# The head of an expert layer in another order: query steps of the first panel first, the first four experts weighed between steps ten and eleven, tile 1's turned copies on ScalarE

## The chip, the cores and the metric

The kernel runs as one program on one core of a Trainium2 chip. A core has five engines that run their own instruction streams and meet at semaphores: TensorE (PE in the profile, PEld its weight loads), VectorE (DVE), ScalarE (ACT), GpSimd (POOL) and SyncE (SP); 16 DMA engines move the data. The metric is the device time of one execution in microseconds (us).

## The reference

The program computes two blocks of two layers each on 256 tokens of width 1024. Only the second half of each layer of the second block matters here, a layer of product-key experts ("peer"), which comes twice:

```python
def peer(h, w_query, sub_keys, expert_u, expert_v):
    q = (hf @ w_query).reshape(T, PEER_HEADS, 2, PEER_HALF)
    scores = jnp.einsum("thpd,hpnd->thpn", q, sub_keys).astype(jnp.float32)
    top_v, top_i = lax.top_k(scores, PEER_TOPK)
    ...
    best_v, best_pos = lax.top_k(cand_v, PEER_TOPK)
    expert_idx = jnp.take_along_axis(cand_i, best_pos, axis=-1)
    gates = jax.nn.softmax(best_v, axis=-1).astype(h.dtype)
    ...
        a = jax.nn.gelu(jnp.einsum("td,thkd->thk", xc["h"], u))
        return jnp.einsum("thk,thkd->td", xc["g"] * a, vv)
```

There are 8 heads with 16 experts each per token, from 16,384 experts; a head's query has two halves of 128, each scored against 128 keys. Every expert has a row u (dotted with the token) and a row v (added with the weight), 1024 float32 numbers each.

## The kernel before

`experts(...)` builds one expert layer and is called twice. The 256 tokens are two tiles of 128 (t = 0, 1). A unit is one head of one tile: 16 units, 16 experts each, 256 experts i = 0 to 255 in all, where expert i means one expert row per token of the tile.

**Query steps.** A step is a pair (c, t): column block c of 128 of the query weights (16 of them, two per head) times tile t, written by `project_step` into a PSUM bank as q transposed; ScalarE copies it out (`move_queries`), TensorE multiplies it with the keys (`score`), ScalarE copies the scores out (`move_scores`). The list `steps` holds the order: (0..7, t 0), (0..7, t 1), then 8..15 likewise. A panel of the weights has four column blocks: panel 0 lies in the slot of the ring whose halves are "p0a", "p0b", panel 1 in "p1a", "p1b". `EARLY` = 12 steps run ahead of the first weighing, and alternate between the banks `first` and `fourth` (`apart`); `first` is later the sum of tile 0, so from then on all steps share `fourth`, and `ahead` says for which earlier copy a step has to wait.

**Gathers.** GpSimd issues one indirect DMA per expert i, 128 rows of u and v together (2048 numbers each). The places are taken in turn from a list of 12 names, u_first, spare, out0a, out0b, out1a, out1b, shared, extra, mod, xn, p0a, p0b; after the 24th gather p1a and p1b come in. Gather i waits for the place's last user to be weighed (`v_used`). p0a, gather 10's place, opens when the steps up to `q_done` = PH + 4 = 12 are done, since step twelve is the last that reads panel 0. mod and xn, gathers 8 and 9, open when tile 1 is normalised and copied to PSUM.

**Dots and weights.** VectorE makes one dot product per expert (`unit`), with its choice of the next units' experts cut into sixteen pieces between them (`choose_beside`); `scores_for` says how many moved scores a choice waits for. Four dots make a group: ScalarE takes Gelu of them (`weights`), VectorE multiplies by the gates (`weigh`, at the second expert of the next group), ScalarE makes four diagonal matrices of the weights, TensorE adds diagonal times v row into the tile's sum (`weighted`).

**The turn.** Ahead of the steps TensorE turns the normalised tile (`transposes`) in two halves of 128 x 512 and they are copied to `h2T`: the first by ScalarE (`take_turned`), the second by VectorE (at the end of `normalise`). Then ScalarE copies the tile to PSUM for the dots (`copy_h2`). Tile 1's root comes from `square(1, 1)` and `spread(1)` on ScalarE.

The lists of every engine's work are written out by hand at the end of `vector`, `scalar` and `tensor`.

## Time and profile before

| what | value |
|---|---|
| median of 3 runs | 2357.69 us (2357.37 to 2359.58) |
| profiled execution | 2355.64 us, span 2354.0 us |
| busy: TensorE, VectorE, ScalarE, GpSimd | 90%, 68%, 34%, 24% of the span |
| gathered rows (queue q0) | 587.24 MB of 772.80 MB, 60.5% of the DMA engines' span |
| mean granted TensorE clock | 0.966 |

The span runs from the first to the last instruction; the profiled execution's own time has 1.64 us around it. Times in the rows are counted from the span's start. The first expert layer's head lies at 820 to 905 us, the second's at 1660 to 1750 us. A timeline row gives start, duration, engine, line of the kernel, operation, what is written and read, the count, and in brackets the idle time before it and who ended it. MB are 10^6 bytes.

### The profile page before, as it was taken

What the parts mean: (1) busy time and instruction counts of PE and PEld (TensorE: products, weight loads), DVE (VectorE), ACT (ScalarE), POOL (GpSimd) and SP (SyncE); (2) the same over time, 40 slices, a digit from 0 to 9 for tenths busy, and PEclk for the clock granted to TensorE, in tenths of its full rate; (3) what the DMA queues carried; (4) which work ended last, traced back from release to release, by engine and by line L of the source; (5) the groups of instructions that cost most, each with busy time, mean ns of one, the idle gap of its engine ahead of it and who ended that gap; (6) DMA issues with size and microseconds to landing.
All of it is one profiled execution on the core that took longest, in us unless ns stands there. A gap on an engine that the chain in (4) does not pass through costs nothing.

```text
span 2354.0 us, 25057 instructions
## 1 busy us (share of the span) xinstructions
PE 2107.6 (90%) x8878; PEld 1365.8 (58%) x8878; DVE 1600.3 (68%) x3314; ACT 806.8 (34%) x1745; POOL 565.9 (24%) x611
## 2 busy tenths in 40 slices
PE   8899999999999999997788778999999986887877
PEld 6688877889888665553333333687665542333333
DVE  7688955688967477765776675556586577667755
ACT  5644454544455322222122212455232212221222
POOL 1000010000003024333333333002133433333431
PEclk9999999999999999999999999999999999999889
DMA  8188933588854579999999999854699999999997
GB/s 289 73 306 320 354 115 116 191 317 320 324 179 143 203 267 415 421 421 422 421 421 421 422 421 421 340 197 158 233 382 421 421 421 422 421 421 421 421 421 303
DMA packets 161355, 772.80 MB, mean 328 GB/s; under 512 B 12983, under 2 KB 13367, under 8 KB 89566
## 3 DMA queue, kind: packets, MB, share of 16 engines
q0 software_dynamic: 80640, 587.24, 60.5%
q1 hardware_dynamic: 80606, 184.17, 21.9%
q8 instruction: 61, 1.00, 0.2%
q14 instruction: 48, 0.39, 0.0%
HBM read 770.27 MB, written 1.10 MB: 328 GB/s over the span
## 4 chain that ended last, share of the span: by engine, by line
PE 28%; DMA 28%; DVE 5%; issue 1%; ACT 1%; POOL 0%; another core or an unknown queue 0%; DVEq 0%; POOLq 0%; ACTq 0%
DMA ring<-in_experts_uv_dram,experts_at 16%; PE experts_first L3179 9%; PE experts_fourth L3179 8%; DMA experts_v_slot<-in_experts_uv_dram,experts_at 8%; DMA experts_spare<-in_experts_uv_dram,experts_at 5%; PE experts_fourth L3160 2%; PE mix_sums L233 2%; PE mix_sums L234 1%; PE mix_sums L235 1%; PE experts_first L3133 1%; PE experts_second L3133 1%; DVE ring L2845 1%; PE experts_first L3160 1%; ACT experts_diagonal L3030 1%; DVE experts_v_slot L2845 1%
## 5 line engine op out<-in xcount | busy, mean ns | idle before, releaser
L3030 ACT ACTIVATE experts_diagonal<-ident,experts_weight 128x128 f32<-128x128 f32 x488 | 155.9, 390 | 630.9 <-DVE experts_weight L2900 621.6
L2646 POOL DMA_INDIRECT ring<-in_experts_uv_dram,experts_at x248 | 234.3, 945 | 365.8 <-PE experts_first L3179 192.2
L3179 PE MATMUL experts_first<-ring,experts_diagonal 128*128 128x512 f32 x560 | 266.4, 625 | 48.8 <-ACT experts_diagonal L3030 48.8
L228 DVE TENSOR_TENSOR early_w_lo<-ring,early_w_hi 128x1024 fp32r<-128x1024 f32 x196 | 245.0, 1261 | 95.5 <-ACT early_w_hi L2296 53.4
L3179 PE MATMUL experts_fourth<-ring,experts_diagonal 128*128 128x512 f32 x432 | 214.1, 646 | 47.7 <-ACT experts_diagonal L3030 47.7
L2845 DVE CUSTOM_DVE_ANT_0 ring<-ring,experts_third 128x1024 f32<-128x1024 f32 x140 | 170.5, 1218 | 103.2 <-DMA ring<-in_experts_uv_dram,experts_at 102.2
L3179 PEld LDWEIGHTS experts_first<-ring,experts_diagonal 128*128 128x128 f32 x560 | 109.4, 200 | 187.5 <-issue 126.8
L3179 PE MATMUL experts_fourth<-experts_v_slot,experts_diagonal 128*128 128x512 f32 x368 | 181.7, 639 | 35.1 <-ACT experts_diagonal L3030 32.7
L2845 DVE CUSTOM_DVE_ANT_0 ring<-ring,experts_second 128x1024 f32<-128x1024 f32 x108 | 131.8, 1220 | 89.4 <-DMA ring<-in_experts_uv_dram,experts_at 88.3
L3179 PEld LDWEIGHTS experts_fourth<-ring,experts_diagonal 128*128 128x128 f32 x432 | 87.6, 207 | 170.8 <-issue 111.4
L2845 DVE CUSTOM_DVE_ANT_0 experts_v_slot<-experts_v_slot,experts_second 128x1024 f32<-128x1024 f32 x92 | 112.3, 1220 | 85.0 <-DMA experts_v_slot<-in_experts_uv_dram,experts_at 84.9
L3179 PEld LDWEIGHTS experts_fourth<-experts_v_slot,experts_diagonal 128*128 128x128 f32 x368 | 73.7, 205 | 140.9 <-issue 87.8
L2646 POOL DMA_INDIRECT experts_v_slot<-in_experts_uv_dram,experts_at x118 | 111.6, 946 | 174.0 <-PE experts_fourth L3179 128.4
L233 PE MATMUL mlp_hid<-mix_hT_hi,early_w_hi 128*128 128x256 f32 x512 | 145.5, 284 | 3.9 <-DVE early_w_lo L228 2.0
L235 PE MATMUL mlp_hid<-mix_hT_hi,early_w_lo 128*128 128x256 f32 x512 | 144.8, 283 | 0.0
L234 PE MATMUL mlp_hid<-mix_hT_lo,early_w_hi 128*128 128x256 f32 x512 | 144.8, 283 | 0.0
L678 POOL DMA_DIRECT2D mlp_ada_rows<-in_ada_turned_dram x48 | 25.7, 536 | 458.1 <-DVE mlp_turn_sums L824 308.2
L824 DVE CUSTOM_DVE_ANT_0 mlp_ada_rows<-mlp_ada_rows,mlp_c_row 128x1024 f32<-128x1024 f32 x96 | 117.1, 1220 | 24.1 <-DMA mlp_ada_rows<-in_ada_turned_dram 24.1
L3025 ACT ACTIVATE experts_dots<-experts_dots 128x4 f32<-128x4 f32 x122 | 25.1, 205 | 286.7 <-DVE experts_dots L2845 286.6
L228 DVE TENSOR_TENSOR late_w_lo<-ring,late_w_hi 128x1024 fp32r<-128x1024 f32 (+1 forms) x49 | 66.2, 1358 | 55.4 <-ACT late_w_hi L2296 55.4
L233 PEld LDWEIGHTS mlp_hid<-mix_hT_hi,early_w_hi 128*128 128x128 f32 x512 | 98.0, 191 | 6.5 <-issue 2.5
L234 PEld LDWEIGHTS mlp_hid<-mix_hT_lo,early_w_hi 128*128 128x128 f32 x512 | 98.0, 191 | 1.7
(554 smaller groups left out, 4700.1 us busy)
## 6 DMA issues: line engine op xcount, KB each, us to landing
mlp_ada_rows<-in_ada_turned_dram POOLq DMA_DIRECT2D x48, 1024.0 KB, 8.5
ring<-in_w_in_dram SPq DMA_DIRECT2D x19, 2048.0 KB, 8.3
ring<-in_mlp_w_in_dram SPq DMA_DIRECT2D x16, 2048.0 KB, 11.6
ring<-in_mlp_w_out_dram SPq DMA_DIRECT2D x16, 2048.0 KB, 10.6
ring<-in_gla_w_in_dram SPq DMA_DIRECT2D x6, 2048.0 KB, 9.1
ring<-in_w_out_dram SPq DMA_DIRECT2D x4, 2048.0 KB, 7.7
ring<-in_w_query_dram SPq DMA_DIRECT2D x4, 2048.0 KB, 8.1
experts_v_slot<-in_w_query_dram SPq DMA_DIRECT2D x4, 2048.0 KB, 13.0
```

The costliest lines, as they stand in the source:

```text
L228: return dve.tensor_tensor(out_lo, a, hi.bitcast(F32), ALU.subtract)
L233: pe.matmul(out, at(lhs.hi), to(rhs.hi), start=start, stop=False, **more)
L234: pe.matmul(out, at(lhs.hi), to(rhs.lo), start=False, stop=False, **more)
L235: return pe.matmul(out, at(lhs.lo), to(rhs.hi), start=False, stop=stop, **more)
L678: pool.dma_start(ada_rows[:, slot, :, :], src).then_inc(ada_in[slot], 16)
L824: dve.tensor_tensor_reduce(a, a, c_row[:], 1.0, 0.0, ALU.mult, ALU.add, turn_sums[:, step:step + 1]).then_inc(summed, 1)
L2646: pool.indirect_dma_start(pair(i), None, rows, bass.IndirectOffsetOnAxis(ap=at[:, n, j:j + 1], axis=0)).then_inc(pair_in[slot[i]], 16)
L2845: dve.tensor_tensor_reduce(u_row(i), u_row(i), h2_ps[n // PH], 1.0, 0.0, ALU.mult, ALU.add, dots[:, n, j:j + 1]).then_inc(dots_done, 1)
L3030: act.activation(diagonal[:, i % TOPK, :], K.ident[:], ACT.Copy, scale=weight[:, n, i % TOPK:i % TOPK + 1]).then_inc(diagonal_ready, 1)
L3133: mm = pe.matmul(made[t][:, n, :], yT[:, k, t * P:(t + 1) * P], ring_view(K, out_panels[n] % SLOTS)[:, k, :], start=k == 0, stop=k == KC - 1)
L3160: mm = pe.matmul(apart(s)[:, 0, cut(t)], query_panel(c // 4)[:, k, c % 4 * P:(c % 4 + 1) * P], h2T[:, k, cut(t)], start=k == 0, stop=k == ...
L3179: mm = pe.matmul(y[n // PH][:, b, :], diagonal[:, j, :], v_row(i)[:, b * HALF:(b + 1) * HALF], start=n % PH == 0 and j == 0, stop=False, s ...
```

## The change

`steps` starts with (0..5, t 0), (0..3, t 1), (6, 7, t 0), (4..7, t 1), so that panel 0 has been read after ten steps, and gather 10 waits for ten (`FIRST_PANEL`). The bank `first` serves steps up to the tenth. Between steps ten and eleven TensorE scores step ten, waits for that score's move and weighs experts 0 to 3 (`weighted(0, 0)`); ScalarE has their Gelu and diagonals there (`first_weights`), VectorE multiplies by the gates one expert sooner. Units 2 and 3 wait for 12 moved scores instead of 8. On ScalarE `square(1, 1)` and `spread(1)` move ahead of the copies of steps 2 and 3, and the second half of tile 1's turn is ScalarE's instead of VectorE's.

```diff
-    steps = [(c, t) for first in (0, PH) for t in range(T) for c in range(first, first + PH)]
+    FIRST_PANEL = 10
+    steps = [(c, t) for t, some in ((0, range(6)), (1, range(4)), (0, range(6, PH)), (1, range(4, PH))) for c in some]
+    steps += [(c, t) for t in range(T) for c in range(PH, 2 * PH)]
...
     def apart(s):
-        return first if s < EARLY and s % 2 else fourth
+        return first if s < FIRST_PANEL and s % 2 else fourth
 
     def ahead(s):
 
-        return max(s - 2 if s <= EARLY else s - 1, -1) + 1
+        return max(s - 2 if s <= FIRST_PANEL else s - 1, -1) + 1
...
-        return {0: 2, 1: 4, 2: 8, 4: T * PH + 4, 6: T * PH + PH, 8: T * PH + PH}.get(n, len(steps))
+        return {0: 2, 1: 4, 2: EARLY, 4: T * PH + 4, 6: T * PH + PH, 8: T * PH + PH}.get(n, len(steps))
...
-        pool.wait_ge(q_done, PH + 4)
+        pool.wait_ge(q_done, FIRST_PANEL)
...
-            dve.wait_ge(turned, 2 * t + 2)
-            dve.tensor_copy(halves(h2T, 2 * t + 1),
-                            turn[t][:, 1, :].rearrange("p (k n) -> p k n", k=4)).then_inc(dve_moved, 1)
+            if t == 0:
+                dve.wait_ge(turned, 2)
+                dve.tensor_copy(halves(h2T, 1),
+                                turn[0][:, 1, :].rearrange("p (k n) -> p k n", k=4)).then_inc(dve_moved, 1)
...
-                if j % GROUP == 1 and i // GROUP > weighed[0] and i not in SINGLES:
+                if (j % GROUP == 1 or i == GROUP) and i // GROUP > weighed[0] and i not in SINGLES:
                     weigh(i // GROUP - 1)
...
+        def first_weights():
+            act.wait_ge(dots_done, GROUP)
+            some = dots[:, 0, 0:GROUP]
+            act.activation(some, some, ACT.Gelu_apprx_tanh).then_inc(gelu_done, 1)
+            act.wait_ge(weight_done, 1)
+            for i in range(GROUP):
+                act.activation(diagonal[:, i, :], K.ident[:], ACT.Copy,
+                               scale=weight[:, 0, i:i + 1]).then_inc(diagonal_ready, 1)
+
         def weights(n):
...
+                if g == 0:
+                    move_queries(late[0])
+                    continue
...
         for s in range(6, EARLY):
+            if s == FIRST_PANEL:
+                move_scores(s - 1)
+                first_weights()
             move_queries(s)
-            move_scores(s - 1)
+            if s != FIRST_PANEL:
+                move_scores(s - 1)
         move_scores(EARLY - 1)
...
         for s in range(6, EARLY):
+            if s == FIRST_PANEL:
+                score(s - 1)
+                pe.wait_ge(scores_moved, s)
+                weighted(0, 0)
             project_step(s)
-            score(s - 1)
+            if s != FIRST_PANEL:
+                score(s - 1)
         score(EARLY - 1)
```

TensorE, from the tenth step to experts 4 to 7 of the first expert layer, before the change. A row with `h2T` is a step, one with `keysT` a score, one with `diagonal` the weighing of an expert (two matmuls of 128 x 512 each).

```order
L3160 MATMUL experts_first<-experts_h2T,ring 128x128 x8
L3171 MATMUL experts_fourth<-keysT,experts_q 128x128
L3171 MATMUL experts_first<-keysT,experts_q 128x128
L3160 MATMUL experts_fourth<-experts_h2T,ring 128x128 x8
L3179 MATMUL experts_first<-experts_u_first,experts_diagonal 128x512 x2
L3179 MATMUL experts_first<-experts_spare,experts_diagonal 128x512 x2
L3179 MATMUL experts_first<-ring,experts_diagonal 128x512 x4
L3171 MATMUL experts_fourth<-keysT,experts_q 128x128
L3160 MATMUL experts_fourth<-experts_h2T,ring 128x128 x8
L3179 MATMUL experts_first<-ring,experts_diagonal 128x512 x4
```

The same engine and place after the change:

```order
L3183 MATMUL experts_first<-experts_h2T,ring 128x128 x8
L3194 MATMUL experts_fourth<-keysT,experts_q 128x128
L3194 MATMUL experts_first<-keysT,experts_q 128x128
L3202 MATMUL experts_first<-experts_u_first,experts_diagonal 128x512 x2
L3202 MATMUL experts_first<-experts_spare,experts_diagonal 128x512 x2
L3202 MATMUL experts_first<-ring,experts_diagonal 128x512 x4
L3183 MATMUL experts_fourth<-experts_h2T,ring 128x128 x16
L3194 MATMUL experts_fourth<-keysT,experts_q 128x128 x2
L3183 MATMUL experts_fourth<-experts_h2T,ring 128x128 x8
L3194 MATMUL experts_fourth<-keysT,experts_q 128x128
L3183 MATMUL experts_fourth<-experts_h2T,ring 128x128 x8
L3202 MATMUL experts_first<-ring,experts_diagonal 128x512 x4
```

Before, one score and one step stand between the weighing of experts 0 to 3 (the first eight matmuls with `diagonal`) and of experts 4 to 7; after, four steps and three scores stand there, and all of them write `fourth`.

ScalarE, from behind the square of tile 1's first half to the copy of tile 1's turned half, before. A row with `q<-` is the copy of a step (`move_queries`), one with `scores<-` that of a score:

```order
L3004 ACTIVATE experts_q<-experts_fourth 128x128
L3004 ACTIVATE experts_q<-experts_first 128x128
L3011 ACTIVATE scores<-experts_fourth 128x128
L3011 ACTIVATE scores<-experts_first 128x128
L2980 ACTIVATE experts_second,experts_ssq<-x 128x512
L2986 ACTIVATE experts_std<-experts_ssq,experts_base 128x1
L3016 ACT_TABLE_LOAD
L3016 ACTIVATE experts_e,experts_total<-experts_best,experts_shift 128x16
L3004 ACTIVATE experts_q<-experts_fourth 128x128
L3004 ACTIVATE experts_q<-experts_first 128x128
L3011 ACTIVATE scores<-experts_fourth 128x128
L2991 ACTIVATE experts_h2T<-experts_second 128x4x128
```

And after, from the squares on:

```order
L2983 ACTIVATE experts_second,experts_ssq<-x 128x512 x2
L2989 ACTIVATE experts_std<-experts_ssq,experts_base 128x1
L3009 ACTIVATE experts_q<-experts_fourth 128x128
L3009 ACTIVATE experts_q<-experts_first 128x128
L3016 ACTIVATE scores<-experts_fourth 128x128
L3016 ACTIVATE scores<-experts_first 128x128
L3021 ACT_TABLE_LOAD
L3021 ACTIVATE experts_e,experts_total<-experts_best,experts_shift 128x16
L3009 ACTIVATE experts_q<-experts_fourth 128x128
L3009 ACTIVATE experts_q<-experts_first 128x128
L3016 ACTIVATE scores<-experts_fourth 128x128
L2995 ACTIVATE experts_h2T<-experts_second 128x4x128 x2
```

The square of the second half (before in the fifth row, now the second of the first row's pair) and the root (`experts_std`) moved ahead of the four copies of steps 2 and 3, and the copy to `experts_h2T` is there twice.

## Rows read from the trace of the kernel before

**Rows 1.** The page's chain that ended last, shares by engine.
```profile
PE 28%; DMA 28%; DVE 5%; issue 1%; ACT 1%; POOL 0%; another core or an unknown queue 0%; DVEq 0%; POOLq 0%; ACTq 0%
```

**Rows 2.** Windows; after each engine's busy us: granted clock, DMA share, GB/s.
```profile
842.00:868.00 26.00, 23.19 (x172) 19.92 (x171) 20.52 (x69) 8.63 (x25) 8.58 (x9) 1.00 0.97 380
868.00:876.00 8.00, 7.33 (x51) 6.00 (x50) 6.62 (x21) 4.21 (x12) 1.88 (x2) 1.00 0.58 209
876.00:898.00 22.00, 21.22 (x76) 11.51 (x75) 21.93 (x77) 3.94 (x15) 9.30 (x10) 1.00 0.99 385
898.00:1480.00 582.00, 489.24 (x1277) 226.25 (x1276) 384.57 (x937) 129.41 (x391) 222.44 (x235) 0.94 1.01 421
1688.00:1714.00 26.00, 23.47 (x165) 20.54 (x164) 19.87 (x67) 8.49 (x25) 9.20 (x10) 0.93 0.94 365
1714.00:1722.00 8.00, 7.32 (x55) 6.36 (x55) 6.62 (x22) 4.30 (x13) 1.88 (x2) 1.00 0.60 218
1722.00:1744.00 22.00, 21.22 (x77) 11.62 (x76) 21.93 (x76) 4.05 (x16) 8.56 (x10) 1.00 1.00 387
```

**Rows 3.** GpSimd's timeline, first expert layer: start us, duration, operation, [idle before].
```profile
861.23 0.94 POOL L2646 DMA_INDIRECT experts_xn<-in_experts_uv_dram,experts_at  x1 [1.12 <-ACT experts_second L2997]
871.22 0.94 POOL L2646 DMA_INDIRECT ring<-in_experts_uv_dram,experts_at  x1 [9.06 <-PE experts_first L3160]
...
876.64 0.94 POOL L2646 DMA_INDIRECT experts_u_first<-in_experts_uv_dram,experts_at  x1 [3.24 <-PE experts_first L3179]
...
887.06 0.94 POOL L2646 DMA_INDIRECT ring<-in_experts_uv_dram,experts_at  x1 [4.33 <-PE experts_first L3179]
```

**Rows 4.** TensorE's timeline in the same stretch.
```profile
858.94 1.95 PE L3160 MATMUL experts_fourth<-experts_h2T,ring 128*128 128x128 f32 x16
...
870.78 0.39 PE L3171 MATMUL experts_fourth<-keysT,experts_q 128*128 128x128 f32 x2
871.31 0.49 PE L3171 MATMUL experts_first<-keysT,experts_q 128*128 128x128 f32 x2
...
874.38 1.98 PE L3179 MATMUL experts_first<-experts_u_first,experts_diagonal 128*128 128x512 f32 x4 [0.17 <-ACT experts_diagonal L3030]
...
881.35 0.38 PE L3171 MATMUL experts_fourth<-keysT,experts_q 128*128 128x128 f32 x2
...
884.30 3.70 PE L3179 MATMUL experts_first<-ring,experts_diagonal 128*128 128x512 f32 x8 [0.78 <-ACT experts_diagonal L3030]
```

**Rows 5.** ScalarE's timeline in the same stretch.
```profile
854.42 0.60 ACT L2980 ACTIVATE experts_second<-x 128x512 f32<-128x512 f32 x1
...
855.25 0.29 ACT L2986 ACTIVATE experts_std<-experts_ssq,experts_base 128x1 f32<-128x1 f32 x1
...
858.54 0.60 ACT L2991 ACTIVATE experts_h2T<-experts_second 128x512 f32<-128x512 f32 x1 [0.26 <-PE experts_second L3142]
...
872.13 1.28 ACT L3025 ACT_TABLE_LOAD   x1
873.42 0.20 ACT L3025 ACTIVATE experts_dots<-experts_dots 128x4 f32<-128x4 f32 x1
```

**Rows 6.** VectorE's timeline in the same stretch.
```profile
855.58 0.17 DVE L2694 RECIPROCAL experts_rstd<-experts_std 128x1 f32<-128x1 f32 x1 [3.60 <-issue]
...
879.66 0.87 DVE L2798 MAX8 experts_value<-scores 128x8 f32<-128x128 f32 x4
...
883.66 0.15 DVE L2900 TENSOR_TENSOR experts_weight<-experts_dots,experts_e 128x4 f32<-128x4 f32 x1
```

**Rows 7.** TensorE's timeline, second expert layer.
```profile
1699.32 0.80 PE L3171 MATMUL experts_first<-keysT,experts_q 128*128 128x128 f32 x2 [2.53 <-ACT experts_q L3004]
...
1705.68 1.95 PE L3160 MATMUL experts_fourth<-experts_h2T,ring 128*128 128x128 f32 x16
...
1731.04 3.70 PE L3179 MATMUL experts_first<-ring,experts_diagonal 128*128 128x512 f32 x8 [0.78 <-ACT experts_diagonal L3030]
```

**Rows 8.** Window of TensorE behind its wait: busy us, granted clock, DMA, GB/s.
```profile
1698.00:1704.00 6.00, 4.68 (x29) 0.72 0.98 371
```

More of the change, by code:

```diff
@@ L2989, in take_turned @@
         def take_turned(t):
-            act.wait_ge(turned, 2 * t + 1)
-            act.activation(halves(h2T, 2 * t), turn[t][:, 0, :].rearrange("p (k n) -> p k n", k=4),
-                           ACT.Copy).then_inc(act_moved, 1)
+            for h in range(t + 1):
+                act.wait_ge(turned, 2 * t + h + 1)
+                act.activation(halves(h2T, 2 * t + h), turn[t][:, h, :].rearrange("p (k n) -> p k n", k=4),
+                               ACT.Copy).then_inc(act_moved, 1)
         def copy_h2(t):
-            act.wait_ge(act_moved, t + 1)
-            act.wait_ge(dve_moved, t + 1)
+            act.wait_ge(act_moved, 2 * t + 1)
+            if t == 0:
+                act.wait_ge(dve_moved, 1)
             act.activation(h2_ps[t], xn[:, t, :], ACT.Copy).then_inc(h2_there, 1)
@@ L3081, in scalar @@
         square(1, 0)
+        square(1, 1)
+        spread(1)
         move_queries(2)
@@ L3085, in scalar @@
         move_scores(3)
-        square(1, 1)
-        spread(1)
         gates(0)
@@ L3154, in project_step @@
                     pe.wait_ge(act_moved, t + 1)
-                if some.stop == KC:
-                    pe.wait_ge(dve_moved, t + 1)
+                if some.stop == KC and t == 0:
+                    pe.wait_ge(dve_moved, 1)
+                if some.stop == KC and t == 1:
+                    pe.wait_ge(act_moved, 3)
             if ahead(s):
@@ L3241, in tensor @@
                     project_step(late[k])
-                weighted(n, k)
+                if g:
+                    weighted(n, k)
                 if g in SPREAD:
```

## The prediction

> **What bounds the kernel now.** I read the chain first [rows 1]: TensorE and the DMA hold 28% each, so neither engine alone sets the end. Then I read windows of both expert layers [rows 2]. From 898 to 1480 us the DMA engines are busy all the time at 421 GB/s. A layer fetches 256 gathers of 128 x 2048 x 4 bytes, 1.049 MB each, so one gather takes 2.49 us there. A stream that runs without a break cannot catch up, so what its head loses the layer's end loses too. The head is where it is not full: 209 GB/s in 868 to 876 and 385 in 876 to 898 in the first layer, 218 and 387 in the second. By 898 the first layer has moved 380 x 26 + 209 x 8 + 385 x 22 = 20.0 MB; by 1744 the second has moved 365 x 26 + 218 x 8 + 387 x 22 = 19.75 MB. A full stream from 868 (9.88 MB done) and from 1714 (9.49 MB) would have reached 22.5 and 22.1 MB: 5.9 and 5.6 us are lost per head. That is all there is to win.
>
> What opens the stream stands in GpSimd's rows [rows 3]. Gather 9 goes out at 861.23; gather 10 waits 9.06 us for step twelve and goes at 871.22; gather 12 waits for the first weighed expert and goes at 876.64; gather 16 (it takes the place of expert 4, so it waits for the fifth weighed expert) at 887.06. TensorE's rows [rows 4] are the clock of all three: it works nearly without a gap, so whoever moves work on TensorE moves the gathers.
>
> **The change, part by part.** I use first-layer times.
>
> (a) Square and root of tile 1 go ahead of the moves of steps 2 and 3 on ScalarE. Now the root is made at 855.25 [rows 5] and VectorE sits idle 3.60 us for it, until 855.58 [rows 6]. The inputs are there, so VectorE normalises 3.6 us earlier. Its copy of tile 1 is gone too, so its first dot product comes earlier still; but its fifth then waits for ScalarE's weights, see (c).
>
> (b) Step six now is tile 1's first, so TensorE can't start it until both halves of the turned tile are copied, one after the other on ScalarE, 0.60 us each [rows 5]. Before, step six was of tile 0 and covered those copies. In the first layer ScalarE reaches its Exp without the square and root (854.42 to 855.54, 1.1 us), so the turning starts 1.1 us earlier; the last turned half is there at 857.95, copies end at 858.6, step six starts at 858.65 against 858.94 [rows 4]: 0.3 us gained. In the second layer TensorE itself was late there (it waited 2.53 us and then ran slow, [rows 7, 8]), so the turning keeps its place and the second copy costs 1.0 us: step six at 1706.65 against 1705.68 [rows 7].
>
> (c) Gather 10 needs ten steps, not twelve. Six steps with five scores fill 858.94 to 870.78 [rows 4], 2.01 us for a step with its score, 0.22 of it the score's. So it goes 2 x 2.01 + 0.3 = 4.3 us earlier in the first layer (866.9) and 4.0 - 1.0 = 3.05 us earlier in the second. Gather 9 is still in flight then: the hole at 868 to 876 closes. The weighing of experts 0 to 3 follows the tenth score as it followed the twelfth: its score at 871.31, Gelu's table at 872.13, Gelu at 873.42, TensorE at 874.38 [rows 4, 5]. All 4.3 us earlier: 870.07, and gathers 12 to 15 with it. But the step that covered most of this wait (step twelve, put between the twelfth score and 874.38) isn't there any more: TensorE idles from the tenth score's end (871.31 + 0.49 - 4.3 = 867.5) to 870.07, 2.6 us.
>
> (d) What comes between experts 0 to 3 and experts 4 to 7 on TensorE decides. Now it is a score and a step: from 881.35 to 884.30 [rows 4], 0.78 of it waiting. After the change it is steps 10, 11, 12, 13 and the scores of 10, 11, 12: 4 x 1.79 + 3 x 0.22 = 7.8 us of work. And it no longer alternates between two banks. Each step or score that needs the one before moved by ScalarE first costs 871.31 - 870.78 = 0.53 us from the end of a step to the next start (the last two scores before the weighing stand so): step 11, score 11 and score 12 each pay it. Step 12 waits for the move of score 11, which is through 872.13 - 871.31 = 0.82 us after the score's start, 0.6 beyond its work. That is 2.2 us of waits. Experts 0 to 3 last 881.35 - 874.38 = 6.97, so they end at 877.04, and step 13 ends at 877.04 + 7.8 + 2.2 = 887.1.
> VectorE is no faster. Its choice for units 2 and 3 now asks for twelve scores instead of eight. Before, it began at 879.66; now the twelfth is moved at 882.7. From there to the weights of experts 4 to 7 it took 883.66 - 879.66 = 4.0 us [rows 6], and 0.64 more to TensorE's start at 884.30. So 882.7 + 4.64 = 887.4. The later road decides: experts 4 to 7 start at 887.4, 3.1 us later than now, although those before started 4.3 us earlier. In the second layer, 1.3 us worse: 1731.04 + 4.4 = 1735.4.
>
> (e) What the stream makes of it. Gather 16 follows TensorE's start by 887.06 - 884.30 = 2.76 us: 890.2 and 1738.15. Gathers 0 to 15 are 16.78 MB. A full stream is through with them at 868 + (16.78 - 9.88)/0.421 = 884.4, so it runs dry 6 us before gather 16 is issued. How late a dry stream starts again no row gives alone. After gather 10's issue 1.06 MB of it passed by 876, a lag of 2.3 us; to 898, with all later hesitations, 9.53 MB passed, 4.1 us. I take 2.6, near the first, since this is one hole. Then by 898 there are 16.78 + 0.421 x (898 - 890.2 - 2.6) = 18.97 MB against 20.02: **2.5 us lost** (2.2 to 4.0). By 1744 there are 16.78 + 0.421 x 3.25 = 18.15 MB against 19.75: **3.8 us lost** (3.5 to 5.3). After that TensorE's group of four takes 8.9 us and the stream's 9.96, so the stream is full again and the loss stays.
>
> Everything else costs nothing: the copy moved off VectorE and the Gelu of experts 0 to 3 replace equal ones; the table loads are as many as before, only the Gelu load now stands in TensorE's way, at 1.28 us between 872.13 and 873.42 [rows 5]. The Trainium skill (ScalarE: Activation LUTs, What ACT_TABLE_LOAD costs) puts a switch at 1.28 us plus 1.38 of drain, 2.66 together. By that the wait before the first weighing would be 1.4 us longer per layer, and the time 2.8 us more; the row shows no drain, Gelu starting 0.01 us after the load, so the sum goes by the row.
>
> **Sum:** 2.5 + 3.8 = 6.3 us. The profiled execution took 2355.64 us (span 2354.0), so it becomes 2361.9. The median of the three timed runs is 2.05 above it, 2357.69, so the forecast is 2364.0.
>
> **Rivals.**
> 1. The clock falls in the new idle time before the first weighing. After 2.53 us of idling the mean granted clock was 0.72 in the 6 us from 1698 [rows 7, 8], which is 6 x 0.28 = 1.7 us of full-clock work; of the two levels, 2.4 and 1.2 GHz, it had the lower for part of them. My idle time is 2.6 us. That delays experts 4 to 7 and so gather 16 by 1.7 us in each layer it hits: 2365.7 to 2367.4. The Trainium skill (TensorE: Matmul & The Clock Gate, HAM oscillation) warns that waits between groups of matmuls bring the half clock back; this trace agrees with that drop after 2.53 us of waiting.
> 2. The waits in (d) are hidden, only the 7.8 us of work remain: experts 4 to 7 start at 884.9 and 1732.9, gather 16 goes at 887.6 and 1735.7. By 898 the first layer then has 20.06 MB, no loss; the second 19.2 MB, 1.3 us lost: 2359.0. For it: VectorE works ahead at first. Against: each wait is a one-bank hand-over that rows 4 show.
> 3. Faster: the stream never runs dry at gather 16. Then both heads' 5.9 + 5.6 us are won: 2346.2. It decides where TensorE starts experts 4 to 7: at 884.4 - 2.6 - 2.76 = 879.0 or before for all of it. Against: 7.8 us of steps stand behind 877.04. For: the late stretch at step 3 (TensorE idle 2.53 us in the second layer), whose cause I don't know, may vanish as ScalarE's order changes there, which would bring all forward by about 2 us.
>
> **How the numbers follow.** 0.2% (4.7 us) is about what a measurement of this kernel can tell from no change. The forecast has 0.42, rival 1 0.20, rival 2 0.24, rival 3 0.14. Of the forecast's 0.42, 0.06 falls below 2362.4. So faster 0.14, same 0.24 + 0.06 = 0.30, slower 0.56. The range runs from 2356, leaving out most of rival 3, to 2370, both lags at 4.1 and one fallen clock. The forecast's own range is 2361 to 2367.
>
> **What would show it.** The DMA should be full from 868 to 884, with gather 10 issued at 867; then a hole from about 885 to 892; gather 16 at 890; TensorE idle 2.6 us before the first weighing, experts 4 to 7 at 887.4; VectorE idle about 5 us before its choice for units 2 and 3 and again before its fifth expert's weights. From 898 on every row should stand 2.5 us later, and at the end 6.3. The prediction is wrong if gather 16 goes out before 887, or if a late head is made good further on, where the windows now show 421 GB/s.

## Result and the profile after

The changed kernel takes 2369.23 us, the median of four runs (2367.54 to 2371.11), against 2357.53 for the kernel before (four runs, 2355.35 to 2359.58). The ratio is 1.0048, with a 95% interval of 1.0035 to 1.006: slower, by 11.7 us. The profiled execution took 2369.61 us (span 2368.0), at the same mean granted clock as before, 0.966.

I set the two traces side by side at each layer's first gather. It goes out at 842.07 and 1696.02 us now, at 840.86 and 1687.53 before. So 1.2 of the span's 14.0 us is there before the first expert layer, where nothing was changed (over the traces of all the kernels here this point lies anywhere from 840.84 to 847.09); 8.49 - 1.21 = 7.3 us come between the two layers' first gathers, 14.0 - 8.49 = 5.5 behind the second layer's. Below, a time "less the offset" has 1.21 taken off in the first layer and 8.49 in the second, so that it can be laid on a time of before.

The windows of both heads, with the columns of [rows 2]:

```profile
843.00:869.00 26.00, 22.23 (x148) 18.87 (x147) 22.53 (x76) 8.56 (x24) 8.91 (x10) 0.93 0.95 369
869.00:885.00 16.00, 12.86 (x50) 7.38 (x49) 7.79 (x20) 3.91 (x11) 5.62 (x6) 0.89 0.85 311
885.00:888.00 3.00, 2.49 (x20) 2.33 (x20) 0.00 (x0) 0.50 (x2) 0.00 (x0) 1.00 0.93 328
888.00:899.00 11.00, 10.26 (x50) 6.58 (x50) 10.34 (x45) 2.46 (x10) 1.88 (x3) 1.00 0.40 147
899.00:1490.00 591.00, 496.11 (x1312) 230.36 (x1311) 393.53 (x963) 131.53 (x399) 226.08 (x238) 0.95 1.01 421
1697.00:1723.00 26.00, 21.97 (x161) 18.78 (x159) 22.07 (x74) 8.83 (x25) 8.75 (x10) 1.00 0.96 371
1723.00:1739.00 16.00, 12.81 (x50) 7.53 (x50) 7.79 (x20) 3.64 (x10) 5.63 (x6) 0.89 0.93 348
...
1742.00:1753.00 11.00, 10.63 (x47) 6.42 (x47) 11.00 (x46) 2.23 (x10) 2.89 (x4) 1.00 0.36 130
```

The old hole of [rows 2] (209 GB/s in 868 to 876) has mostly closed: 311 and 348 GB/s in the 16 us from 869 and 1723. In its place stands a deeper one: 147 and 130 GB/s over 11 us, where the forecast had a hole of about 7. From 843 to 899 the first layer moves 369 x 26 + 311 x 16 + 328 x 3 + 147 x 11 = 17.2 MB, where before had 20.0 in 56 us; the second 17.9 against 19.75 (415 GB/s in its three us from 1739). At 421 GB/s, and with the few tenths by which these windows and the offsets differ, that is 6.6 and 4.9 us lost, 11.5 together. Behind the heads the stream runs at 421 GB/s as before, so this is nearly all of the 7.3 + 5.5 = 12.8 us.

GpSimd's timeline, first expert layer, which answers to [rows 3] (gathers 10, 12, 15 and 16):

```profile
870.84 0.93 POOL L2648 DMA_INDIRECT ring<-in_experts_uv_dram,experts_at  x1 [7.60 <-PE experts_first L3183]
...
877.84 0.94 POOL L2648 DMA_INDIRECT experts_u_first<-in_experts_uv_dram,experts_at  x1 [4.83 <-PE experts_first L3202]
...
883.17 0.94 POOL L2648 DMA_INDIRECT ring<-in_experts_uv_dram,experts_at  x1 [0.78 <-PE experts_first L3202]
896.07 0.94 POOL L2648 DMA_INDIRECT ring<-in_experts_uv_dram,experts_at  x1 [11.96 <-PE experts_first L3202]
```

Between gathers 15 and 16 GpSimd waits 11.96 us for TensorE, where before it waited 4.33. That is the new hole. TensorE's timeline says what it was doing; these rows answer to [rows 4]:

```profile
852.86 0.49 PE L3194 MATMUL experts_first<-keysT,experts_q 128*128 128x128 f32 x2 [1.04 <-ACT experts_q L3009]
...
858.71 0.49 PE L3194 MATMUL experts_fourth<-keysT,experts_q 128*128 128x128 f32 x2 [1.79 <-ACT experts_q L3009]
...
861.01 3.52 PE L3183 MATMUL experts_fourth<-experts_h2T,ring 128*128 128x128 f32 x16 [0.94 <-ACT experts_h2T L2995]
...
874.10 3.47 PE L3202 MATMUL experts_first<-experts_u_first,experts_diagonal 128*128 128x512 f32 x4 [2.68 <-ACT experts_diagonal L3030]
...
879.30 3.60 PE L3202 MATMUL experts_first<-ring,experts_diagonal 128*128 128x512 f32 x8
882.73 1.95 PE L3183 MATMUL experts_fourth<-experts_h2T,ring 128*128 128x128 f32 x16
885.05 2.05 PE L3183 MATMUL experts_fourth<-experts_h2T,ring 128*128 128x128 f32 x16 [0.37 <-ACT experts_q L3009]
...
887.78 0.46 PE L3194 MATMUL experts_fourth<-keysT,experts_q 128*128 128x128 f32 x2 [0.46 <-ACT scores L3016]
888.61 2.05 PE L3183 MATMUL experts_fourth<-experts_h2T,ring 128*128 128x128 f32 x16 [0.37 <-ACT scores L3016]
...
893.31 3.70 PE L3202 MATMUL experts_first<-ring,experts_diagonal 128*128 128x512 f32 x8
```

Three things are to be seen. From 882.73 to 893.31 stand the four steps and three scores, with four waits of 0.37 to 0.46 us, one of them in a row left out. Ahead of 874.10 TensorE waits 2.68 us, and expert 0 then takes 3.47 us instead of 1.98. And step six, at 861.01, takes 3.52 us instead of 1.95, behind waits of 1.79 and 0.94 us that were 0.98 and nothing before.

The second layer has the same weighing, behind a wait of the same length, and this time step six at full speed:

```profile
1712.42 0.49 PE L3194 MATMUL experts_fourth<-keysT,experts_q 128*128 128x128 f32 x2 [1.37 <-ACT experts_q L3009]
...
1714.73 2.02 PE L3183 MATMUL experts_fourth<-experts_h2T,ring 128*128 128x128 f32 x16 [0.94 <-ACT experts_h2T L2995]
...
1726.31 2.37 PE L3202 MATMUL experts_first<-experts_u_first,experts_diagonal 128*128 128x512 f32 x4 [2.67 <-ACT experts_diagonal L3030]
...
1731.51 3.60 PE L3202 MATMUL experts_first<-ring,experts_diagonal 128*128 128x512 f32 x8
```

Windows of TensorE around the two slow places of the first layer (busy us, granted clock, DMA share, GB/s):

```profile
859.00:866.00 7.00, 6.06 (x41) 0.76 1.01 422
873.00:880.00 7.00, 5.91 (x10) 0.76 0.82 298
```

The granted clock there is 0.76 on average: of its two levels, 2.4 and 1.2 GHz, the lower for part of the seven us.

### The profile page after: what moved, and what is told of

The parts are those of the page before. It is cut to its first block, busy times and chain, and to the rows that moved or that the text cites. A ratio compares the mean times of both kernels' runs of the same rounds, so it can differ in the third digit from the quotient of the medians.

```text
span 2368.0 us, 25057 instructions
## 1 busy us (share of the span) xinstructions
PE 2109.6 (89%) x8878; PEld 1369.0 (58%) x8878; DVE 1599.1 (68%) x3312; ACT 808.1 (34%) x1747; POOL 567.7 (24%) x611
## 4 chain that ended last, share of the span: by engine, by line
DMA 29%; PE 29%; DVE 4%; ACT 2%; issue 2%; POOL 0%; another core or an unknown queue 0%; DVEq 0%; POOLq 0%; ACTq 0%
DMA ring<-in_experts_uv_dram,experts_at 14%; DMA experts_v_slot<-in_experts_uv_dram,experts_at 10%; PE experts_first L3202 10%; PE experts_fourth L3202 8%; DMA experts_spare<-in_experts_uv_dram,experts_at 3%; PE experts_fourth L3183 2%; PE mix_sums L233 1%; PE mix_sums L234 1%; PE mix_sums L235 1%; PE experts_first L3154 1%; PE experts_second L3154 1%; DMA experts_xn<-in_experts_uv_dram,experts_at 1%; DMA experts_u_first<-in_experts_uv_dram,experts_at 1%; PE experts_first L3183 1%; DVE ring L2848 1%
## 5 line engine op out<-in xcount | busy, mean ns | idle before, releaser
L3202 PE MATMUL experts_first<-ring,experts_diagonal 128*128 128x512 f32 x560 | 263.8, 620 | 42.5 <-ACT experts_diagonal L3047 42.5
L3202 PE MATMUL experts_fourth<-ring,experts_diagonal 128*128 128x512 f32 x432 | 221.1, 664 | 59.0 <-ACT experts_diagonal L3047 59.0
L3202 PE MATMUL experts_fourth<-experts_v_slot,experts_diagonal 128*128 128x512 f32 x368 | 174.8, 618 | 31.3 <-ACT experts_diagonal L3047 28.9
## 6 DMA issues: line engine op xcount, KB each, us to landing
ring<-in_mlp_w_in_dram SPq DMA_DIRECT2D x16, 2048.0 KB, 11.3
```

What stands on the lines that cost most here:

```text
L3202: mm = pe.matmul(y[n // PH][:, b, :], diagonal[:, j, :], v_row(i)[:, b * HALF:(b + 1) * HALF], start=n % PH == 0 and j == 0, stop=False, s ...
```

## The experiments

The forecast's theory is that the work and the waits between the two weighings cost the time, at full clock. The first rival is the clock that falls in the new idle times. A second rival came up from the trace of the changed kernel: the signals of steps three and four reach ScalarE late while GpSimd issues its gathers, and the change moves that delay. Times are medians of 5 to 12 runs, against runs of the kernel before on the same chip: 2358.1 us for the first four kernels, 2356.5 for the next four, 2357.42 for the last two.

### The weighing back behind step twelve

The changed order of steps, gather 10 at ten steps and ScalarE's new order stay; the weighing of experts 0 to 3 goes back to where it was.

```diff
-        return first if s < FIRST_PANEL and s % 2 else fourth
+        return first if s < EARLY and s % 2 else fourth
...
-            if s == FIRST_PANEL:
-                score(s - 1)
-                pe.wait_ge(scores_moved, s)
-                weighted(0, 0)
             project_step(s)
-            if s != FIRST_PANEL:
-                score(s - 1)
+            score(s - 1)
```

> The changed kernel with one part undone: experts 0 to 3 are weighed behind step twelve again, with the two banks alternating up to there; step order, gather 10 behind ten steps, ScalarE's order and the turned copies stay changed. Theory A (the loss is the four steps between the weighing of experts 0 to 3 and of 4 to 7): gather 16 goes out about 16 us after gather 10 as before, the hole behind gather 15 is gone, nearly all of the loss comes back: 2357 to 2359.5 us, 0 to 2 us above the kernel before, since step six still starts 0.6 to 0.9 us late. Rival B (the loss is in the step order and in the copies on ScalarE, which make step six wait and cool TensorE): more than half of the loss stays, over 2363 us.

Measured: 2361.66 us, ratio 1.0013 (1.0004 to 1.0023), 3.6 us above before, where the changed kernel is 11.7 above. Most of the loss comes back, though less than the 2357 to 2359.5 us expected. TensorE's timeline, first layer:

```profile
858.26 0.49 PE L3187 MATMUL experts_fourth<-keysT,experts_q 128*128 128x128 f32 x2 [1.76 <-ACT experts_q L3009]
...
860.56 3.75 PE L3176 MATMUL experts_fourth<-experts_h2T,ring 128*128 128x128 f32 x16 [0.94 <-ACT experts_h2T L2995]
...
864.53 2.94 PE L3176 MATMUL experts_first<-experts_h2T,ring 128*128 128x128 f32 x16
...
888.86 3.70 PE L3195 MATMUL experts_first<-ring,experts_diagonal 128*128 128x512 f32 x8 [0.78 <-ACT experts_diagonal L3044]
```

The early weighing, with the steps behind it and the clock that falls at it, carries about two thirds of the loss. The rest goes with steps four to six by these rows: the late score and the turned tile's copies, 1.76 and 0.94 us of waiting, and slow steps behind them. No run tests that share by itself.

### Only the square and root first

The kernel before, with `square(1, 1)` and `spread(1)` ahead of the copies of steps 2 and 3, and nothing else.

```diff
         square(1, 0)
+        square(1, 1)
+        spread(1)
         move_queries(2)
         move_queries(3)
         move_scores(2)
         move_scores(3)
-        square(1, 1)
-        spread(1)
```

> The kernel before with one part of the change: square and root of tile 1 ahead of the copies of steps 2 and 3 on ScalarE. VectorE then normalises about 3.5 us earlier and gather 8 goes out at about 856 instead of 859. Theory A: TensorE's chain is bound by steps and by ScalarE's Exp, so step six starts at most 1 us earlier, 0 to 2 us faster: 2355.5 to 2357.5. Rival C (the longer burst of gather issues holds up TensorE's signals, which came 3.2 us late for step four in the changed kernel and 1.7 us late for step three before): the fifth step is signalled late here too, step six starts no earlier or up to 1 us later, and the time is the same or up to 2 us more.

Measured: 2358.55 us, ratio 1.0006 (0.9997 to 1.0015), no difference, as the rival in the expectation had it. But the waits moved, as in the changed kernel:

```profile
852.73 0.49 PE L3171 MATMUL experts_first<-keysT,experts_q 128*128 128x128 f32 x2 [1.04 <-ACT experts_q L3004]
...
858.51 0.49 PE L3171 MATMUL experts_fourth<-keysT,experts_q 128*128 128x128 f32 x2 [1.73 <-ACT experts_q L3004]
859.71 1.95 PE L3160 MATMUL experts_fourth<-experts_h2T,ring 128*128 128x128 f32 x16
```

Before, the first layer's two scores waited 1.82 and 0.98 us, 2.80 together; here it is 1.04 and 1.73, 2.77 together. What goes from one comes back in the other. Step six follows the turning without a wait here, since it is still tile 0's, and runs at full speed.

### TensorE kept busy through the new waits

The changed kernel with 19 matmuls of zeros per expert layer, into banks that hold nothing then: 6 ahead of score four, 4 ahead of step six, 9 ahead of the first weighing.

```diff
         project_step(5)
+        pe.wait_ge(xn_done, 3)
+        warm(pe, K, second[:, 0, :], 6)
         score(4)
...
         transposes(1, 1)
+        pe.wait_ge(q_moved, 6)
+        warm(pe, K, first[:, 0, :], 4)
...
                 pe.wait_ge(scores_moved, s)
+                warm(pe, K, first[:, 0, :], 9)
                 weighted(0, 0)
```

> The changed kernel with 19 dummy matmuls of 512 columns per expert layer in three of TensorE's waits: 6 before score four, 4 before step six, 9 between the tenth score and the first weighing, each about 0.21 us. Nothing else changes. If the half clock made the measured loss larger than forecast (step six took 3.52 us instead of 1.95, experts 0 and 1 5.2 to 5.6 instead of 3.5), the granted clock stays at 1.00 from 858 to 880 and from 1712 to 1734, experts 4 to 7 start 2 to 3 us earlier in the first layer and 1.5 to 2 in the second: 2364 to 2366 us, the mechanism of the forecast at full clock. If the clock has no part, the time stays at 2369 or rises by the dummies' own time.

Measured: 2364.86 us, ratio 1.0033 (1.002 to 1.0046): 6.8 us above before, where the changed kernel stands 11.7 above. The two intervals overlap in part, so the 4.9 us are uncertain by several; the rows carry the verdict. Windows of TensorE over the two stretches (where the changed kernel has a clock of 0.84 and 0.92, with 17.53 and 17.82 us busy):

```profile
858.00:880.00 22.00, 21.45 (x123) 1.00 1.00 401
1712.00:1734.00 22.00, 21.12 (x127) 1.00 0.97 365
```

And this kernel's timeline:

```profile
870.15 2.33 PE L365 MATMUL experts_first<-zero 128*128 128x512 f32 x9 [0.37 <-ACT scores L3016]
872.37 1.98 PE L3202 MATMUL experts_first<-experts_u_first,experts_diagonal 128*128 128x512 f32 x4
...
889.91 3.70 PE L3202 MATMUL experts_first<-ring,experts_diagonal 128*128 128x512 f32 x8
```

With the clock at 1.00 experts 4 to 7 start 889.91 - 842.58 = 47.3 us after the layer's first gather; the forecast had 887.4 - 840.86 = 46.5. The time, 6.8 us above before, is the forecast's sum of 6.3. So the forecast's theory gives the kernel at full clock, and what was measured beyond it goes, as far as these runs can tell, with the clock. The late score is still in this kernel: it starts 16.1 us after the first gather, in the changed kernel 16.6.

### Gather 8 held for step six

The changed kernel with one more wait on GpSimd.

```diff
         pool.wait_ge(xn_done, 2 * T)
+        pool.wait_ge(q_done, 6)
         gather(8)
```

> The changed kernel, with gather 8 held until six steps are done (it goes out about 858.7 instead of 856.8 in the first layer; gather 7 is in flight until 866, so the stream doesn't miss it). Rival C (gather issues in a burst hold up TensorE's signals): step four's signal comes 1 to 2 us earlier, score four starts earlier, and the time falls by 1 to 4 us. If the late signal has another cause, it stays at 3 us behind the step and the time stays within 1 us of 2369.

Measured: 2367.63 us, ratio 1.0044 (1.0032 to 1.0056), 9.5 us above before against 11.7 for the changed kernel: the intervals overlap, so the time is not told apart. The wait is:

```profile
858.42 0.49 PE L3195 MATMUL experts_fourth<-keysT,experts_q 128*128 128x128 f32 x2 [0.38 <-ACT experts_q L3010]
...
860.72 2.02 PE L3184 MATMUL experts_fourth<-experts_h2T,ring 128*128 128x128 f32 x16 [0.94 <-ACT experts_h2T L2996]
```

Score four waits 0.38 us instead of 1.79, 0.66 instead of 1.37 in the second layer, and step six keeps its full speed. No work on TensorE or ScalarE was touched: a later issue on GpSimd alone made the score early. Score three still waits, 1.04 and 2.49 us, and gathers 2 to 7 still go back to back. The first weighing was slow as before in both layers, 3.41 and 3.12 us for expert 0 behind 2.67 us of waiting each.

### Gathers paced, on the kernel before

That led to a version that holds each gather from 4 to 8 for the step of its number, on the kernel before.

```diff
         for i in range(2, 7):
+            if i >= 4:
+                pool.wait_ge(q_done, i)
             gather(i)
         pool.wait_ge(x_done, 2 * T)
+        pool.wait_ge(q_done, 7)
         gather(7)
         pool.wait_ge(at_ready, 1)
         pool.wait_ge(xn_done, 2 * T)
+        pool.wait_ge(q_done, 8)
         gather(8)
```

> The kernel before, with gathers 4 to 8 each held until 4 to 8 query steps are done, so that GpSimd doesn't issue gathers 2 to 7 in one burst of 7 us. The stream has two to three gathers queued all the time, so it needs none of them sooner. If the burst holds up TensorE's signals, the wait for score three (1.82 and 2.53 us) falls under 0.6, everything behind it starts 1 to 2 us earlier and the time falls by 2 to 4 us: 2354 to 2356. If the cause is another, the wait stays and so does the time, 2358 plus or minus 1; it rises if pacing starves the stream.

Measured: 2354.11 us, ratio 0.9987 (0.9979 to 0.9996), 2.4 us faster than before.

```profile
855.39 0.49 PE L3175 MATMUL experts_first<-keysT,experts_q 128*128 128x128 f32 x2
...
859.29 0.39 PE L3175 MATMUL experts_fourth<-keysT,experts_q 128*128 128x128 f32 x2
```

Both scores now follow with no wait, and gather 10 goes out 27.4 us after the first gather instead of 30.4.

### Paced, with the square and root first

> The paced kernel, with square and root of tile 1 ahead of the copies of steps 2 and 3 besides. If burst and late root are two separate waits in one chain, this frees both: TensorE's steps start 2 to 3 us earlier than before in each layer, gather 10 goes out 2 to 3 us earlier, and the time is 2352 to 2355, the best so far. If only one of them counts, it equals the paced kernel.

Both edits above on the kernel before. Measured: 2351.73 us, ratio 0.998 (0.9971 to 0.9989), 4.8 us faster. By the medians it and its sister at the end of this section are the fastest here; its interval overlaps that of the paced kernel alone, and gather 16 goes out at nearly the same time in both (43.0 and 43.2 us after the first gather), so what the square and root add isn't told apart. Its windows over the second and third stretch of [rows 2]:

```profile
868.00:876.00 8.00, 7.38 (x30) 4.37 (x31) 6.62 (x16) 3.66 (x11) 3.67 (x4) 1.00 0.99 369
876.00:898.00 22.00, 21.23 (x84) 12.19 (x83) 21.57 (x80) 5.02 (x18) 9.16 (x11) 1.00 0.98 387
```

The 209 GB/s of 868 to 876 have become 369, and no second hole follows.

### Late steps one expert group later

The kernel kept busy (above), with the scores from twelve and the steps from thirteen on one group of experts later on TensorE and ScalarE, so that three steps instead of four stand between the first two weighings; the next panel's place opens four gathers later to fit.

```diff
-                if EARLY < EARLY + g <= len(steps):
-                    score(EARLY + g - 1)
-                if k < len(late):
-                    project_step(late[k])
+                if EARLY < EARLY + g - 1 <= len(steps):
+                    score(EARLY + g - 2)
+                if 1 <= g and EARLY + g - 1 < len(steps):
+                    project_step(EARLY + g - 1)
...
-        if i == 2 * len(START):
+        if i == 2 * len(START) + GROUP:
```

> The changed kernel with the dummy matmuls (2364.9), and steps 12 and up each one group later, so that three steps and two scores stand between the weighing of experts 0 to 3 and of 4 to 7 instead of four and three; places p1a and p1b come in four gathers later so as not to wait for their panel. Theory A with both roads of my forecast: TensorE is ready 2 to 3 us earlier, but VectorE's weights of experts 4 to 7 still stand behind its choice for units 2 and 3, which waits for twelve scores; so TensorE now waits and experts 4 to 7 start at most 0.5 us earlier: 2363 to 2365.5. If VectorE's road doesn't bind, 2359 to 2361.

Measured: 2368.35 us, ratio 1.0048 (1.0035 to 1.0061). My expectation failed: it stands 11.9 us above before, the kernel that it started from 6.8. TensorE's timeline, then VectorE's:

```profile
886.76 2.05 PE L3182 MATMUL experts_fourth<-experts_h2T,ring 128*128 128x128 f32 x16 [0.37 <-ACT scores L3016]
891.46 5.40 PE L3201 MATMUL experts_first<-ring,experts_diagonal 128*128 128x512 f32 x8 [2.64 <-ACT experts_diagonal L3048]
```

```profile
886.81 0.88 DVE L2801 MAX8 experts_value<-scores 128x8 f32<-128x128 f32 x4 [5.66 <-ACT scores L3016]
...
890.82 0.15 DVE L2903 TENSOR_TENSOR experts_weight<-experts_dots,experts_e 128x4 f32<-128x4 f32 x1
```

TensorE is through with its work at 888.8 and waits 2.64 us for VectorE, which began its choice for units 2 and 3 at 886.81 and had the weights 4.0 us later, the forecast's figure. Then eight matmuls take 5.40 us instead of 3.70. In the second layer the same wait, 2.65 us, left them at 3.70. So both of the forecast's roads are real: shorten TensorE's and VectorE's holds at nearly the same place, and in the first layer the idle time costs clock on top.

### And the weights of experts 4 to 7 taken from the middle of the choice

The kernel above, with VectorE multiplying the gates of experts 4 to 7 right when it comes to expert 8, before the choice goes on.

```diff
-                if (j % GROUP == 1 or i == GROUP) and i // GROUP > weighed[0] and i not in SINGLES:
+                if (j % GROUP == 1 or i in (GROUP, 2 * GROUP)) and i // GROUP > weighed[0] and i not in SINGLES:
```

> The kernel with three steps between the weighings, and VectorE weighing experts 4 to 7 ahead of its choice for units 2 and 3 instead of behind it. Theory A: both roads are open, experts 4 to 7 start 2.5 to 3 us earlier than with the dummy matmuls alone, gather 16 lands as early as in the kernel before, and 4 to 6 us come back: 2359 to 2361. Rival B (the loss is elsewhere in the new order): it stays at 2363 or more.

Measured: 2363.24 us, ratio 1.0029 (1.002 to 1.0039), 5.1 us below the one above; 2359 to 2361 was expected, and 2363 or more had been set as the mark of a loss elsewhere.

```profile
887.42 3.60 PE L3201 MATMUL experts_first<-ring,experts_diagonal 128*128 128x512 f32 x8
...
898.10 1.98 PE L3201 MATMUL experts_first<-mod,experts_diagonal 128*128 128x512 f32 x4 [1.64 <-ACT experts_diagonal L3048]
```

The 2.64 us wait is gone (experts 4 to 7 start 45.1 us after the first gather, not 48.0). Part of it returns one group on, as 1.64 us before experts 8 to 11. Against the kernel that was only kept busy (6.8 us above before), this one is 6.7 above: gather 16 goes out 2.3 and 0.6 us earlier in the two layers, yet the time can't be told from it. So one step fewer between the weighings won nothing that these runs can show. The new wait may have eaten it; that is not shown.

### The changed kernel, paced

The pacing of the gathers, on the changed kernel.

> The changed kernel, with gathers 4 to 8 held until 4 to 8 steps are done, as in the paced kernel before (2354.1). If the burst of issues held up TensorE's signals here too, score three and score four wait under 0.6 us each instead of 1.0 to 1.8, TensorE keeps its clock at step six, and the time falls by 3 to 6 us from 2369.2: 2363 to 2366. The hole behind gather 15 must stay (theory A), so it does not come near the paced kernel before: at least 8 us above 2354. If pacing cures the whole loss, the four steps between the weighings were not its cause.

Measured: 2361.81 us, ratio 1.0015 (1.0006 to 1.0024). It is 4.4 us above before, the changed kernel without the pacing 11.7: 7.3 us back, more than the 3 to 6 expected, and 7.7 us above the paced kernel before, where 8 or more were. The kernel before gained 2.4 by the same pacing, so the whole change costs 4.4 + 2.4 = 6.8 us on paced gathers. It contains the square and root in front, though; against the paced kernel that has these too (4.8 us faster than before), the rest of the change costs 4.4 + 4.8 = 9.2. Its first layer, and the first weighing of its second layer:

```profile
857.94 0.39 PE L3198 MATMUL experts_fourth<-keysT,experts_q 128*128 128x128 f32 x2
...
860.14 2.02 PE L3187 MATMUL experts_fourth<-experts_h2T,ring 128*128 128x128 f32 x16 [0.94 <-ACT experts_h2T L2999]
...
871.73 2.40 PE L3206 MATMUL experts_first<-experts_u_first,experts_diagonal 128*128 128x512 f32 x4 [2.68 <-ACT experts_diagonal L3034]
...
1720.87 1.95 PE L3206 MATMUL experts_first<-experts_u_first,experts_diagonal 128*128 128x512 f32 x4 [2.68 <-ACT experts_diagonal L3034]
```

The late signals and the slow step six are gone. The 2.68 us before the first weighing and the long stretch of steps stay; the slow experts behind the wait stay in the first layer (2.40 us for expert 0, and 3.17 for expert 1), not in the second (1.95). GpSimd still waits 11.96 us for gather 16. What is left is the early weighing, the steps behind it and the copies ahead of step six, with one fallen clock in it.

### The paced kernel, with the earlier weights

The paced kernel with the square first, and the weights of experts 4 to 7 multiplied at expert 8: the condition reads `(j % GROUP == 1 or i == 2 * GROUP)`.

> The best kernel so far (paced, square first: 2351.7), with VectorE weighing experts 4 to 7 ahead of its choice for units 2 and 3. There TensorE waits 0.78 us for these weights, so gather 16 can go out 0.8 us earlier in each layer, where the stream is just dry: 0 to 2 us faster, 2350 to 2352. If the weights of experts 8 to 11 come later for it, nothing is won.

Measured: 2352.3 us, ratio 0.9977 (0.9968 to 0.9987).

```profile
886.39 3.60 PE L3183 MATMUL experts_first<-ring,experts_diagonal 128*128 128x512 f32 x8
```

The 0.78 us that experts 4 to 7 always waited [rows 4] is gone and gather 16 goes 1.0 us earlier; the time can't be told from that of the paced kernel with the square first. The stream was full there already: the DMA engines are 0.98 and 0.99 busy over 874 to 882 and 882 to 904 of this trace.

### All kernels beside one number

When gather 16 goes out, counted from the layer's first gather (GpSimd's timelines), and the median against the kernel before on the same chip:

| kernel | gather 16, first / second layer, us | both layers against before | same trace, first gather to the end, against before | time against before |
|---|---|---|---|---|
| before | 46.2 / 46.3 | 0 | 0 | 0 |
| changed | 54.0 / 52.3 | +13.8 | +12.8 | +11.7 |
| changed, busy, late steps later | 52.2 / 52.4 | +12.1 | +11.3 | +11.9 |
| changed, gather 8 held | 50.8 / 52.3 | +10.6 | +9.3 | +9.5 |
| changed, kept busy | 50.1 / 50.3 | +7.9 | +6.4 | +6.8 |
| changed, busy, later, weights earlier | 47.8 / 49.7 | +5.0 | +6.5 | +6.7 |
| weighing back at twelve | 50.0 / 47.4 | +4.9 | +4.7 | +3.6 |
| changed, paced | 49.6 / 47.4 | +4.5 | +3.9 | +4.4 |
| square first | 45.9 / 45.4 | -1.2 | 0.0 | +0.4 |
| paced | 43.2 / 42.7 | -6.6 | -5.4 | -2.4 |
| paced, square first | 43.0 / 42.5 | -7.0 | -4.7 | -4.8 |
| paced, square first, weights earlier | 42.0 / 41.5 | -9.0 | -5.9 | -5.1 |

The fourth column leaves out the stretch ahead of the first gather, which no version changes and which differs by up to 6.3 us between the traces. Where gather 16 is later than before, the time follows it nearly one for one, within 2.1 us. Where it is earlier, less is gained: from one paced kernel to the next gather 16 goes out earlier, and the fourth column hardly moves. The stream is full by then: in the paced kernel too the DMA engines are 0.94 busy over 872 to 880 and 0.99 over 880 to 902.

## Why the prediction was right, and which term was too small

The kernel is slower by the mechanism forecast: the old hole mostly closes, and a new one opens ahead of gather 16, with four steps and three scores between the first two weighings. Its size was not forecast: 11.7 us against 6.3, above rival 1's 2367.4 us too. Point by point, first and second layer, with times less the offset.

- **(a) VectorE earlier.** Held. It makes the reciprocal at 853.11, 851.9 less the offset, with no idle before it, 3.7 us earlier than [rows 6]; 3.6 was forecast. It bought nothing.
- **(b) Step six.** Forecast 858.65 and 1706.65, came 859.80 and 1706.24. The wait for ScalarE's copies is there, 0.94 us in both layers. In the first layer score four waited 1.79 us for the late signal of step four, which the forecast did not have: 1.15 us late. Then the step ran at half speed, 3.52 us for 1.95: 1.57 us more.
- **(c) Gather 10 and the first weighing.** Forecast 866.9 and 1714.9, came 869.63 and 1714.56; the weighing 870.07 and 1718.07, came 872.89 and 1717.82. The first layer's 2.8 us are those of (b); the second layer held. The stream was fuller than before but not full up to the new hole, as the forecast had it: 311 and 348 GB/s. TensorE's idle time was 2.68 and 2.67 us (forecast 2.6). Gelu's table load stood in the way as the rows of before said: 871.75 for 1.28 us, and Gelu at 873.04. So the Trainium skill's drain of 1.38 us behind a load (ScalarE: Activation LUTs, What ACT_TABLE_LOAD costs) is not in this trace either.
- **The term that was too small: the weighing at full clock.** The forecast gave experts 0 to 3 their 6.97 us. Experts 0 and 1 alone took 5.20 us in both layers (874.10 to 879.30, 1726.31 to 1731.51), 3.54 with the clock at 1.00: 1.66 us more each time. This is rival 1, priced at 1.7 us and given 0.20. It struck in both layers, and in the first at step six too, where I had not looked for it. The Trainium skill (TensorE: Matmul & The Clock Gate, HAM oscillation) names this danger of waits between groups of matmuls; the trace agrees here, with half clock behind 2.68 and 2.67 us.
- **(d) Between the weighings.** Forecast 10.36 us (7.8 of work, 2.2 of waits, and VectorE's road 0.3 later still), came 10.58: four waits of 0.37 to 0.46 us, and the two roads a few tenths apart. VectorE began its choice at 888.66 and had the weights 4.0 us later at 892.66, as forecast; ScalarE began the diagonals at 892.85, TensorE went on at 893.31 without a wait. The kernel whose late steps were moved showed that VectorE's road does bind.
- **(e) The stream.** Gather 16 was forecast at 890.2 and 1738.15, came 894.86 and 1739.79. In the first layer the 4.7 us are 1.15 + 1.57 at step six, 1.66 in the weighing and 0.3 in small parts; in the second the 1.6 us are the weighing's. The restart of the dry stream was cheaper than the 2.6 us taken: by 899 some 17.17 - 16.78 = 0.39 MB of gather 16 and later had passed, so it lagged 899 - 896.07 - 0.39/0.421 = 2.0 us; 2.1 in the second layer by the same working. So the lag was taken 0.6 and 0.5 us too large, which hid part of the miss. The losses are 6.6 and 4.9 us, where 2.5 and 3.8 were forecast.
- **The rivals.** Rival 2 (the waits are hidden) is out: they stand in the rows. Rival 3's condition, experts 4 to 7 at 879.0, was missed by 13 us. But its last sentence pointed at something real: the late stretch at step 3, whose cause I didn't know. It did not vanish; it moved from score three to score four, where an idle time of 0.94 us stood next to it.

Of the 11.7 us, about 7 stay when the clock is kept up (6.8, kept busy), and the whole change costs as much on paced gathers (6.8). The remaining 5 go with the clock, uncertain by several since the intervals overlap. The late signals' share overlaps with that: pacing took 7.3 us from the changed kernel and 2.4 from the kernel before, and how much of the difference is clock and how much signal was not separated.

## What to carry to other kernels

When work is moved out from between two waits, ask what it covered there: the step that was taken from before the first weighing had hidden a 2.7 us wait, and the same steps, put behind it, delayed the next buffers. In a stream that can't catch up, find the one issue that reopens it (here gather 16) and judge each order by when that goes out. An idle time of TensorE is to be priced with the slower matmuls behind it, here 1.4 to 1.7 us behind six of eight gaps of 2.64 to 2.68 us.

## What was not expected of the hardware

While GpSimd issues gathers back to back, 0.94 us each with 0.30 between, the end of a TensorE step reaches ScalarE late. In the changed kernel GpSimd issues seven from 848.30 to 857.69, the first six 0.30 us apart and the last after 1.17. ScalarE is through with its Exp at 855.98, step four's matmuls end at 855.1 by the trace, and yet its copy starts at 858.38:

```profile
858.38 0.28 ACT L3009 ACTIVATE experts_q<-experts_fourth 128x128 f32<-128x128 f32 x1 [2.41 <-PE experts_first L3183]
```

Later in the same layer, with GpSimd quiet, such a copy starts by the end of its step (step seven's at 866.58, where its matmuls end at 866.54). Spreading the issues over the steps removed the waits in every paced kernel, and holding one gather cut one from 1.79 to 0.38 us, with nothing else changed. So when the gathers are issued decides it. It is not the load of the DMA engines as such: in the 8 us from 6 us after the first gather they are 0.87 to 1.00 busy in the paced kernel, whose two scores follow there without a wait, and 0.85 to 1.01 in the kernel before, which has its 1.82 us wait there. Which part of the chip holds the signal back is open.

The clock did not fall behind every gap. It fell behind 2.53 us [rows 7, 8], 2.64, 2.67 and 2.68 us, and behind 1.79 and 0.94 us close together; the same pair as 1.37 and 0.94 us in the second layer left step six at 2.02 us, its full speed, and 2.68 us in the second layer of the paced changed kernel left expert 0 at 1.95, 2.65 in the second layer of the kernel with the late steps later left experts 4 to 7 at 3.70. Nor does the length of the gap order them: 2.43 us at 970 in the changed kernel were followed by a granted clock of 0.72 (970 to 976). What decides between them is left open.
